# The MLP's second product as Strassen's seven products of halves

**Trace summary.** One profiled execution on the slowest core, in us unless ns is written; L12 is line 12 of the kernel. 1 busy time (PEld: TensorE's weight loads), 2 busy tenths in 40 slices (PEclk: granted clock), 3 DMA queues, 4 the chain that ended last, 5 costly groups with the idle time before them and its releaser, 6 DMA issues.

```text
span 1808.8 us, 32622 instructions; the slowest of 8 cores (1798.7 to 1808.8 us)
## 1 busy us (share of the span) xinstructions
PE 1728.3 (96%) x11824; PEld 855.8 (47%) x11824; DVE 894.9 (49%) x1197; ACT 841.6 (47%) x1416; POOL 107.4 (6%) x118
## 2 busy tenths in 40 slices
PE   5999998899999999999899999989999999999998
PEld 2444566544444444444334456665444444444443
DVE  4557767694410155105585576767744002550075
ACT  7457767764411144015544586767544003440063
POOL 3000000000000000010120000000000000001000
PEclk9999999899999999999999999999999999999999
DMA  9803423854485445665996042358444854456565
GB/s 235 148 1 48 107 55 83 185 149 71 70 130 81 70 74 87 96 94 94 207 199 138 1 84 70 84 99 233 75 74 70 127 84 71 71 86 105 90 146 169
DMA packets 241227, 188.03 MB, mean 104 GB/s; under 512 B 139824, under 2 KB 226096, under 8 KB 240816
## 3 DMA queue, kind: packets, MB, share of 16 engines
q0 software_dynamic: 89776, 94.08, 34.9%
q1 hardware_dynamic: 151296, 91.85, 20.3%
HBM read 235.95 MB, written 23.07 MB: 143 GB/s over the span
## 4 chain that ended last, share of the span: by engine, by line
PE 86%; DVE 4%; issue 3%; DMA 3%; ACT 3%; DVEq 0%; ACTq 0%; SPq 0%; POOL 0%; POOLq 0%
PE pp L384 40%; PE pp L794 23%; PE pp L746 6%; PE pp L621 4%; PE pp L706 4%; PE pp L645 2%; PE pp L667 2%; PE pp L583 1%; DVE tmp L1435 1%; PE pp L566 1%; DMA wbV<-w_in 1%; ACT ebf L1013 1%; DVE h L1438 1%; DMA hT<-xsP 1%; DMA hT<-xs 1%
## 5 line engine op out<-in xcount | busy, mean ns | idle before, releaser
L1450 DVE SCALAR_TENSOR_TENSOR hidT<-pp,sqr 128x512 bf16<-128x512 f32 x256 | 175.4, 690 | 412.5 <-ACT sqr L1093 412.3
L1093 ACT ACTIVATE sqr<-pp 128x512 f32<-128x512 f32 x256 | 152.8, 597 | 237.4 <-PE pp L384 208.4
L384 PE MATMUL pp<-x2T,wbB 128*128 128x512 bf16 x1024 | 223.6, 379 | 0.0
L384 PE MATMUL pp<-x2T,wbA 128*128 128x512 bf16 x1024 | 223.6, 379 | 0.0
L794 PE MATMUL pp<-wbA,hidT 128*128 128x512 bf16 x1024 | 223.6, 379 | 0.0
L794 PE MATMUL pp<-wbB,hidT 128*128 128x512 bf16 x1024 | 223.6, 379 | 0.0
L1113 ACT COPY fbuf<-pp 128x512 f32<-128x512 f32 x64 | 37.2, 582 | 381.1 <-PE pp L794 381.1
L1013 ACT ACTIVATE ebf<-pp 128x1024 bf16<-128x1024 f32 (+1 forms) x152 | 145.8, 1008 | 72.7 <-PE pp L667 71.7
L794 PEld LDWEIGHTS pp<-wbB,hidT 128*128 128x128 bf16 x1024 | 100.3, 98 | 120.7
L384 PEld LDWEIGHTS pp<-x2T,wbB 128*128 128x128 bf16 x1024 | 100.3, 98 | 120.7
L794 PEld LDWEIGHTS pp<-wbA,hidT 128*128 128x128 bf16 x1024 | 100.1, 98 | 120.9
(11 more groups left out here) (148 smaller groups left out, 2149.3 us busy)
## 6 DMA issues: line engine op xcount, KB each, us to landing
h<-x SPq DMA_DIRECT2D x32, 512.0 KB, 11.9
wbA<-w_mlp_in POOLq DMA_DIRECT2D x16, 1024.0 KB, 8.8
wbB<-w_mlp_in POOLq DMA_DIRECT2D x16, 1024.0 KB, 8.8
wbA<-w_mlp_out POOLq DMA_DIRECT2D x16, 1024.0 KB, 8.4
wbB<-w_mlp_out POOLq DMA_DIRECT2D x16, 1024.0 KB, 8.3
Vn<-v_natural SPq DMA_DIRECT2D x16, 768.0 KB, 5.5
h_between<-h SPq DMA_DIRECT2D x16, 512.0 KB, 6.5
h<-h_between SPq DMA_DIRECT2D x16, 512.0 KB, 15.6
```

What stands on the lines that cost most here:

```text
L384: ins = nc.tensor.matmul(ps, lhsT=lhs_list[i], rhs=rhs_list[i], start=(i == 0), stop=(i == n - 1))
L1093: act_(out=sqr[:, q % 2, :], in_=bank(HB[q % 4]), func=AF.Square).then_inc(a_hsq, 1)
L1450: v.scalar_tensor_tensor(out=hidT[:, fb * 4 + q // 2, (q % 2) * 512:(q % 2 + 1) * 512], in0=bank(HB[q % 4]), scalar=0.0, in1=sqr[:, q % 2, ...
```

**Starting point.**

- median of 2 runs: 1812.08 us (1809.26 to 1814.89)
- the profiled execution: its own time: 1809.86 us
- the profiled execution: span of the slowest core: 1808.8 us (cores 1798.7 to 1808.8)
- busy on that core: PE 96%, DVE 49%, ACT 47%, POOL 6%
- `down`, in the chain of waits: 110.51 us for each 512 matmuls, four times
- HBM: 143 GB/s over the span

**Task.**

```python
# x (8, 2048, 1024), D_MODEL = 1024, D_FF = 4096, two layers
for i in range(2):
    xn = rmsnorm(h, pre_mix_g[i])
    gq, gk, gv, gg, glr, dq, dk, dv = split(xn @ w_in[i])
    mix = concatenate([gla(gq, gk, gv, gg, glr), dilated(dq, dk, dv)]) @ w_out[i]
    h = h + rmsnorm(mix, post_mix_g[i])
    xn = rmsnorm(h, pre_mlp_g[i])
    f = square(relu(xn @ w_mlp_in[i])) @ w_mlp_out[i]     # (2048, 4096) @ (4096, 1024)
    h = h + rmsnorm(f, post_mlp_g[i])
    h = h + sigmoid(h @ w_ple_gate[i]) * (p[i] @ w_ple_proj[i])
```

**Patch.** For each half of the tokens, `down` splits the activations into four quadrants (tokens 0 to 511 and 512 to 1023, features 0 to 2047 and 2048 to 4095: a, b, c, d) and `w_mlp_out` into four (rows and columns in halves), and computes seven products of 64 matmuls instead of eight. Sums of activations (cd, ca, ad, ab, bd) are made by VectorE, 20 a half, each of 128x2048 bf16, mostly in place in `hidT`; seven weight tables, five of them sums, are put in a DRAM table `w2s_d` by GpSimd and the queues, once a layer: 9 of the 16 row groups during `gla`, 7 during `dilated`, five sums of 128x512 bf16 a group. The weights of `down` are then read from that table in bf16, in chunks of 512 KB into four buffers that lie over the two old ones. ScalarE copies products 0 and 1 into both row halves of `fbuf`, VectorE adds products 2 to 6 to it, 32 additions of 128x512 a half. GpSimd issues the bias table and the weights of the dilated attention's queries and keys behind its first nine groups. In the second half, rows 12 to 15 are normed and added to `h` ahead of the last two products, rows 8 to 11 after them.

```diff
+NPROD = 7
+WSUM = (0, 1, 5, 2, 3, 4, 6)
+KT_GLA = 9
...
+    w2s_d = nc.dram_tensor("w2_sums", [DEPTH, NPROD, 128, 16, 512], BF16).ap()
...
+            def hidden(prod, kt, tt):
+                ts = slice(tt * 128, (tt + 1) * 128)
+                t2 = slice(512 + tt * 128, 512 + (tt + 1) * 128)
+                if prod == 0 or prod == 6:
+                    return hidT[:, kt, ts]
+                if prod == 1:
+                    return hidT[:, 16 + kt, t2]
+                if prod == 2:
+                    return cds[(kt // 4) % 2][:, kt % 4, ts]
+                if prod == 5:
+                    return hidT[:, 16 + kt, ts]
+                return hidT[:, kt, t2]
             def down(hf):
...
+                for prod in range(NPROD):
+                    for j in range(4):
+                        nc.tensor.wait_ge(d_wd[j], 16 * (m * NPROD + prod + 1))
+                        if prod == 0:
+                            nc.tensor.wait_ge(v_hid, m * 64 + 8 * j + 8)
+                        elif prod == 1:
+                            nc.tensor.wait_ge(v_hid, m * 64 + 32 + 8 * j + 8)
                         else:
-                                ins = nc.tensor.matmul(bank(OB[tt]), lhsT=hidT[:, blk * 8 + fc, tt * 128:(tt + 1) * 128], rhs=wb[:, fc, :],
+                            nc.tensor.wait_ge(v_hs, m * 20 + HSUM_AT[("cd", "ca", "ad", "bd", "ab")[prod - 2], j])
+                        for tt in range(4):
+                            if j == 0:
+                                if prod == 1:
+                                    nc.tensor.wait_ge(v_hid, m * 64 + 61 + tt)
+                                elif prod == 0 and hf == 1:
+                                    nc.tensor.wait_ge(v_acc, adds_of(m - 1, 6, tt))
+                                elif prod == 2 or prod == 3:
+                                    nc.tensor.wait_ge(a_fb, m * 16 + (prod - 2) * 8 + 2 * tt + 2)
+                                elif prod >= 4:
+                                    nc.tensor.wait_ge(v_acc, adds_of(m, prod - 2, tt))
+                            for kc in range(4):
+                                ins = nc.tensor.matmul(product_bank(prod, tt), lhsT=hidden(prod, 4 * j + kc, tt), rhs=wd[j][:, kc, :],
+                                                       start=(j == 0 and kc == 0), stop=(j == 3 and kc == 3))
+                            if j == 3:
                                 ins.then_inc(p_m2, 1)
+                            elif tt == 3:
+                                ins.then_inc(p_ch, 1)
...
+                for prod in range(2):
+                    cs = slice(512 * (1 - prod), 512 * (2 - prod))
+                    for tt in range(4):
+                        nc.scalar.wait_ge(p_m2, prod_of(m, prod, tt))
...
+                        nc.scalar.copy(out=fbuf[:, tt, cs], in_=product_bank(prod, tt)).then_inc(a_fb, 1)
+                        nc.scalar.copy(out=fbuf[:, 4 + tt, cs], in_=product_bank(prod, tt)).then_inc(a_fb, 1)
+                if hf == 1:
+                    cast(l, 0)
+                    cast(l, 1)
+                    for tt in range(4):
+                        nc.scalar.wait_ge(v_acc, adds_of(m, 4, tt))
+                        square_f(l, 8 + tt, 4 + tt)
...
+            def hidden_sum(hf, kind, j):
...
+                a, b = hidT[:, ka, 0:512], hidT[:, kb, 0:512]
+                c, d = hidT[:, ka, 512:1024], hidT[:, kb, 512:1024]
+                if kind == "cd":
+                    nc.vector.wait_ge(v_hid, (m + 1) * 64)
+                    if j == 0:
...
+                    elif j >= 2:
+                        nc.vector.wait_ge(p_ch, chunk_of(m, 2, j - 2))
+                    v.tensor_tensor(out=cds[j % 2][:, :, :], in0=c, in1=d, op=ALU.add).then_inc(v_hs, 1)
+                elif kind == "ca":
+                    nc.vector.wait_ge(v_hs, m * 20 + HSUM_AT["cd", j])
+                    v.tensor_tensor(out=c, in0=c, in1=a, op=ALU.subtract).then_inc(v_hs, 1)
+                elif kind == "ad":
+                    if j < 3:
+                        nc.vector.wait_ge(p_ch, chunk_of(m, 3, j))
+                    else:
+                        nc.vector.wait_ge(p_m2, prod_of(m, 3, 3))
+                    v.tensor_tensor(out=c, in0=a, in1=d, op=ALU.add).then_inc(v_hs, 1)
+                elif kind == "ab":
+                    nc.vector.wait_ge(v_hs, m * 20 + HSUM_AT["ad", j])
+                    v.tensor_tensor(out=a, in0=a, in1=b, op=ALU.add).then_inc(v_hs, 1)
...
+                    nc.vector.wait_ge(v_hs, m * 20 + HSUM_AT["ab", j])
+                    v.tensor_tensor(out=b, in0=b, in1=d, op=ALU.subtract).then_inc(v_hs, 1)
+            def add_product(hf, prod, tt, rows, ch, op):
...
+                out = fbuf[:, 4 * rows + tt, ch * 512:(ch + 1) * 512]
+                v.tensor_tensor(out=out, in0=out, in1=product_bank(prod, tt), op=op).then_inc(v_acc, 1)
+            def down(hf):
...
+                hidden_sum(hf, "cd", 0)
+                hidden_sum(hf, "cd", 1)
+                hidden_sum(hf, "ca", 0)
+                hidden_sum(hf, "ca", 1)
+                hidden_sum(hf, "cd", 2)
+                hidden_sum(hf, "ca", 2)
+                hidden_sum(hf, "cd", 3)
+                hidden_sum(hf, "ca", 3)
+                for tt in range(4):
+                    nc.vector.wait_ge(p_m2, prod_of(m, 2, tt))
+                    nc.vector.wait_ge(a_fb, m * 16 + 8 + 2 * tt + 2)
+                    add_product(hf, 2, tt, 1, 0, ALU.add)
+                    add_product(hf, 2, tt, 1, 1, ALU.subtract)
+                for j in range(3):
+                    hidden_sum(hf, "ad", j)
+                    hidden_sum(hf, "ab", j)
+                    hidden_sum(hf, "bd", j)
+                for tt in range(4):
+                    nc.vector.wait_ge(p_m2, prod_of(m, 3, tt))
...
+                    add_product(hf, 3, tt, 1, 1, ALU.add)
+                hidden_sum(hf, "ad", 3)
+                hidden_sum(hf, "ab", 3)
+                hidden_sum(hf, "bd", 3)
+                for tt in range(4):
+                    nc.vector.wait_ge(p_m2, prod_of(m, 4, tt))
...
+                    add_product(hf, 4, tt, 1, 1, ALU.add)
+                    add_product(hf, 4, tt, 0, 0, ALU.add)
+                if hf == 1:
+                    for t in range(12, 16):
+                        residual(l, t)
+                for tt in range(4):
+                    nc.vector.wait_ge(p_m2, prod_of(m, 5, tt))
...
+                    add_product(hf, 5, tt, 0, 0, ALU.add)
+                for tt in range(4):
+                    nc.vector.wait_ge(p_m2, prod_of(m, 6, tt))
...
+                    add_product(hf, 6, tt, 0, 0, ALU.subtract)
+                    add_product(hf, 6, tt, 0, 1, ALU.add)
...
+        def weight_quadrants(l, kt, tiles):
+            src = w2_d[l].rearrange("(a k p) c -> p a k c", a=2, p=128)[:, :, kt, :]
+            if kt >= 2 and kt != KT_GLA and kt != KT_GLA + 1:
+                nc.gpsimd.wait_ge(o_ws, l * 80 + 5 * (kt - 1))
...
+            dma(out=tiles[kt % 2][:, :, :].rearrange("p (a b) c -> p a (b c)", a=2), in_=src).then_inc(d_wq[kt % 2], 16)
+        def weight_sums(l, kt, q, out):
+            gp = nc.gpsimd.tensor_tensor
+            k = l * 16 + kt
+            nc.gpsimd.wait_ge(d_wq[kt % 2], 16 * (l * 8 + kt // 2 + 1))
+            if 0 < kt < KT_GLA:
+                nc.gpsimd.wait_ge(d_sumA, 16 * (l * KT_GLA + kt))
+            elif kt > KT_GLA:
+                nc.gpsimd.wait_ge(d_sumP, 16 * (l * (16 - KT_GLA) + kt - KT_GLA))
+            gp(out=out[:, 0, :], in0=q[:, 1, :], in1=q[:, 3, :], op=ALU.subtract).then_inc(o_ws, 1)
+            gp(out=out[:, 1, :], in0=q[:, 2, :], in1=q[:, 0, :], op=ALU.subtract).then_inc(o_ws, 1)
+            gp(out=out[:, 2, :], in0=q[:, 0, :], in1=q[:, 1, :], op=ALU.add).then_inc(o_ws, 1)
+            if 0 < kt < KT_GLA:
+                nc.gpsimd.wait_ge(d_sumB, 16 * (l * KT_GLA + kt))
+            gp(out=out[:, 3, :], in0=q[:, 0, :], in1=q[:, 3, :], op=ALU.add).then_inc(o_ws, 1)
+            gp(out=out[:, 4, :], in0=q[:, 2, :], in1=q[:, 3, :], op=ALU.add).then_inc(o_ws, 1)
+            nc.gpsimd.wait_ge(o_ws, 5 * (k + 1))
...
+            weight_quadrants(l, 0, wqG)
+            weight_quadrants(l, 1, wqG)
+            nc.gpsimd.wait_ge(o_zero, 2 * (l + 1))
+            for kt in range(KT_GLA):
+                weight_sums(l, kt, wqG[kt % 2], wsG)
+                if kt + 2 < KT_GLA:
+                    weight_quadrants(l, kt + 2, wqG)
...
+            nc.gpsimd.wait_ge(d_sumA, 16 * KT_GLA * (l + 1))
...
             dma(out=biasM[:, :, :, :, :], in_=bias_d.rearrange("p (k r a q) -> p k r a q", k=5, r=4, a=2)).then_inc(d_bias, 16)
             nc.gpsimd.wait_ge(p_gv, (l + 1) * 16)
             nc.gpsimd.wait_ge(p_gk, (l + 1) * 8)
             dma(out=wbB[:, :, :], in_=cols(w_in_d[l], 2064, 512)).then_inc(d_wB, 16)
...
+            weight_quadrants(l, KT_GLA, wqA)
+            weight_quadrants(l, KT_GLA + 1, wqA)
```

(113 more changed lines are left out.)

102 lines of the change are left out of this document (56 added, 46 removed).

**Predicted.** The prediction took TensorE to bound the kernel where the change acts in the MLP. It summed 1812 - 56 (`down`) + 9 (`up` reload, last additions and norms) + 14 (linear attention) = 1779 us, range 1752 to 1812.

**Outcome.** Change in run time: +1.5%.

| | before | after |
|---|---|---|
| median | 1814.08 us (10 runs) | 1845.94 us (11 runs) |
| ratio to the kernel before | | 1.0154 (95% interval 1.012 to 1.0188) |
| the profiled execution, its span | 1809.86, 1808.8 us | 1842.31, 1841.2 us |
| granted clock of the slowest core | 0.991 | 0.976 |

A forecast was written before the change was run, and what follows sets the result against it.

The forecast's parts named there:

- The saving "nearly all of it on the path": In the MLP's `down`: seven products for eight save an eighth of 447 us, 56 us, nearly all on the path.
- 48 us of its work within 97 us of matmuls: In each half of `down`: VectorE's additions (22 us) and sums (26 us) fit inside the matmuls; products hardly wait.
- The forecast's way to a slower kernel: GpSimd groups of 14 us delay dilated attention about 50 us a layer; 2.6 us sums delay the fifth product: 1889 us.
- The 2 us a layer for the last additions and norms: At the end of the MLP: the last additions and norms add about 2 us in each layer.
- The linear attention: GpSimd's loop ends near 150 us and delays the query weights some 7 us a layer, 14 us in all.
- the groups of 14 us: In the linear attention: a GpSimd group takes 14 us, 126 us a loop, delaying dilated attention about 50 us a layer.
- The restart of `up`: Behind the last product of `down`: reloading the first `up` buffer costs about 2.5 us in each layer.

**Why the prediction was wrong.**

**The saving "nearly all of it on the path": this is the step that failed.** The forecast took an eighth of `down`'s 447 us, 56 us, as saved in all four passes, and gave 1779 us in all; the kernel took 1840. Seven products instead of eight did save 13.8 and 13.2 us in the second `down` of each layer, on the slowest cores. In the first they saved nothing: it went from 110.6 and 110.5 us to 117.4 and 113.1 (means of the cores), though its 448 matmuls take 96.8. The main cause of the slower kernel is here, and it has two halves, a wait that was there before and transfers that now end too late for it. ScalarE may not make its first copy out of PSUM until eight DMA transposes have read the rows that lie under its target. The new order makes this copy due 11.5 us after `down` begins, not 43.9 us, and the bank is wanted again at 27.6 us, not 55 us, since the third product goes into the first one's banks. The transposes ended 26 to 29 us after `down` began before the change, and at 46 us on the slowest core after it, where TensorE stood 10.6 us for the copy. With the copy's wait taken away, and the transposes left in place, the kernel took 1811.5 us instead of 1840.3, and the first `down` 102.9 and 103.0 us. The prediction looked at who makes the operands of each product and not at what has to be over before its banks come free.

**The transposes' own length was missed too.** On the slowest cores they took 26 us before the change and 46 after it. Packets, bytes and rate of all transfers while they ran, before and after:

```profile
DMA packets 10528, 4.21 MB, mean 162 GB/s; under 512 B 8479, under 2 KB 10527, under 8 KB 10527
```

```profile
DMA packets 9884, 7.36 MB, mean 157 GB/s; under 512 B 8603, under 2 KB 8603, under 8 KB 9883
```

The rate is nearly the same; 2.1 MB of the bytes are the transposes each time, and the weights beside them went from 2.1 to 5.2 MB. With three quarters of the reads of products 1 to 4 left out, the transposes took 19 us behind the same wait, and the first `down` 100.4 and 100.1 us (one execution). Of the 18.5 us by which the first `down` stood above its matmuls in the mean, the kernel without the wait kept 6 and the one with fewer reads 3.5. Neither is the pure effect of its half: without the wait the transposes also ended earlier, 31 us after `down` began for 39 in the mean, for a reason not shown. Where they ended at 38 to 44 us, over all kernels that were run, `down` took 117.5 us with the wait and 107.8 us without, so of 21 us of loss there the wait is 10, and the rest, late weights among it, 11. The Trainium skill, "DMA: Bandwidth & Descriptors", section "Issuing engines are not separate DMA queues", says that transfers started by ScalarE, SyncE or GpSimd all run on the same 16 engines and interleave. By that rule, the trace agrees: SyncE's transposes took 46 us for 26 when GpSimd's reads beside them grew, and the rate of both together stayed at about 160 GB/s.

**VectorE: right.** The forecast was 48 us of its work within 97 us of matmuls, and hardly a wait. A sum of 2048 bf16 elements took 1.22 us, below the 2.6 us that bounded it and near the half that was expected, an addition 0.68 us; in the second `down` TensorE waited for neither. The forecast's way to a slower kernel had sums of 2.6 us that hold up the fifth product; that did not come about. The Trainium skill, "VectorE: DVE Perf Modes", section "The perf-mode tier table", gives 1224 ns for a `tensor_tensor` of 2048 bf16 elements in SBUF, in its 2x mode; the trace agrees, with 1222 ns. The 2 us a layer for the last additions and norms don't show: the second `down` took 98.0 and 96.8 us in the mean, and the gated input behind it 81.9 and 75.5 us, where it had taken 81.7 and 77.1.

**The linear attention: right mechanism, too small.** The forecast said that GpSimd's loop would end near 150 us and hold back the first query weights by some 7 us a layer. A sum took 1.15 us where 1.3 was assumed, and a group 8.1 us where 8.5 was; the groups of 14 us that could have made the kernel much slower did not come about. The loop's last stores landed at 155 us. The load was issued at 155.7 us, where it had been at 145.4, and then took 19.3 us, where the forecast had the 12.8 us of the kernel before. TensorE stood 11.1 and 9.2 us for it. The stage grew by 11.8 and 7.2 us in the mean (13.2 and 11.7 on the slowest cores, 25 us for the 14 forecast). With the two loads issued inside the loop, all sums kept, the kernel took 1818.7 us, 22 us less, and the stage its old 136 us. So the sums and their transfers cost the linear attention nothing; their place in GpSimd's order did. The seven groups made beside the dilated attention still come with 3 to 6 us more in that stage, for which the forecast had no term; what of it is transfers, and what the clock, was not tried and stays open.

**A pause costs some more behind it.** This term wasn't in the sum. In the pause of 10.6 us in the first `down` (561.9 to 572.4 us on the slowest core) the granted clock fell to one half, 1.2 of 2.4 GHz, and was back 4.6 us after TensorE had gone on (stretch: its length, busy PE, PEld, DVE, ACT, POOL; granted clock):

```profile
566.00:571.00 5.00, 0.00 (x0) 0.00 (x0) 0.00 (x0) 0.00 (x0) 0.00 (x0) 0.58 0.91 194
571.00:577.00 6.00, 4.55 (x11) 1.66 (x12) 0.00 (x0) 5.77 (x13) 0.00 (x0) 0.50 0.00 0
577.00:582.00 5.00, 5.00 (x24) 2.25 (x23) 2.59 (x3) 2.16 (x5) 0.53 (x1) 1.00 0.29 89
```

Eleven matmuls in 4.55 us, then 24 in 5.00. Half of the time in which TensorE worked at the low clock is what that clock cost; averaged over the cores it is 3.5 and 2.0 us in the first `down` and 2.4 and 1.9 us in the linear attention; with the copy's wait away and the two loads moved forward it is 0.8 and 0.5 us, and none.

**The restart of `up`: low.** Forecast 2.5 us a layer for the first weights behind the last product; TensorE waited 5.7 and 4.0 us (they are part of the first `down` above), and the second `up` was 1 to 3 us longer at the lower clock behind it.

**What is left without the missed wait.** With the copy's wait away alone, the kernel took 1811.5 us, 32 us over the forecast. The means of the stages give 12 us for the first `down`, 18 us for the linear attention where 14 was forecast, and 8 us for the dilated attention; another 10 us is the slowest core, which stands 16 us above the mean core where it stood 6 us above it. With the two loads moved forward as well it took 1788 and 1794 us. That is nearer to 1779 us only because the 14 us of the linear attention, which the forecast had counted, are gone too. In both kernels the second half of the MLP works on other numbers, so they show causes and aren't kernels to use.

**What to carry to other kernels.**

When a product is reordered so that its first result is ready earlier, list what each engine waits for before it may take that result away, buffers that lie under its target included: here a wait with some 15 us of slack became the critical one without a line of it changing. And where the metric is the slowest core, a wait for transfers costs more than its mean, for they end at a different time on each core. New work on an engine that also issues transfers costs by what stands behind it in its order; moving two loads forward gave back 22 us with all the work kept, and moving the work itself to a later stage cost 61 us.

**What the runs showed of the hardware.**

- Eight DMA transposes took 26 us beside the old weight loads (2.1 MB while they ran), 46 us beside the table's reads (5.2 MB from 524 to 571 us) and 19 us beside a quarter of these (1.9 MB from 526 to 553 us). The reads were slower there as well: a chunk of 512 KB took a median of 11.5 us to land in that stretch, and 4.5 us over the whole kernel.
- The same eight transposes, in one execution of one kernel, took from 24 to 50 us on the eight cores and in the two layers; before the change they took from 26 to 29 us.
- In a pause of TensorE of about 10 us the granted clock fell to one half before the pause was over, so the matmuls behind it cost another 2 to 3 us.
- A sum of 128x512 bf16 took GpSimd 1.15 us, now and then 2.1, and 45 of them beside the linear attention, with their transfers, did not lengthen it: 136.3 us with them, 136.2 without.
